# A hybrid recurrent decoder on eight cores: the feed-forward's convolution state is copied by ScalarE instead of GpSimd

**Profile.** One profiled execution on the slowest core, in us unless ns is written; L12 is line 12 of the kernel. 1 busy time (PEld: TensorE's weight loads), 2 busy tenths in 40 slices (PEclk: granted clock), 3 DMA queues, 4 the chain that ended last, 5 costly groups with the idle time before them and its releaser, 6 DMA issues.

```text
span 2473.2 us, 39025 instructions; the slowest of 8 cores (2460.0 to 2473.2 us)
## 1 busy us (share of the span) xinstructions
PE 2096.9 (85%) x14772; PEld 1138.8 (46%) x14772; DVE 1812.2 (73%) x3258; ACT 1359.5 (55%) x2572; POOL 535.1 (22%) x1205
## 2 busy tenths in 40 slices
PE   3788763668898899999987888897899899999994
PEld 2566522324443344444444665665444344444442
DVE  3566689975344899999995655654435799999996
ACT  3667742254433865666655656554443666665665
POOL 1244320001110231222221232221111222222210
PEclk9888985679999999999997999998999999999996
DMA  9111200136996312330435212115989303302104
GB/s 192 57 52 52 52 5 1 26 56 97 159 119 100 52 17 36 52 51 2 60 48 95 61 52 61 61 35 81 172 120 134 63 1 52 52 13 40 27 1 153
DMA packets 157228, 158.18 MB, mean 64 GB/s; under 512 B 9184, under 2 KB 128368, under 8 KB 157040
## 3 DMA queue, kind: packets, MB, share of 16 engines
q0 software_dynamic: 97296, 101.25, 29.4%
q1 hardware_dynamic: 59744, 54.45, 7.5%
HBM read 228.89 MB, written 28.02 MB: 104 GB/s over the span
## 4 chain that ended last, share of the span: by engine, by line
PE 58%; DVE 23%; ACT 10%; issue 4%; DMA 3%; POOL 1%; DVEq 0%; SPq 0%; POOLq 0%; ACTq 0%
PE bank L487 19%; PE bank L1280 9%; PE bank L506 8%; PE bank L889 5%; PE bank L1041 4%; PE bank L1685 3%; PE bank L1325 3%; DVE s_cc L584 3%; DVE s_x L611 2%; DMA s_x_kt<-kTc 2%; PE bank L334 2%; DVE s_cc L586 2%; ACT s_f_sq L316 1%; DVE s_c_S L1420 1%; DVE s_x_h L342 1%
## 5 line engine op out<-in xcount | busy, mean ns | idle before, releaser
L487 PE MATMUL bank<-s_f_h,s_wup 128*128 128x512 bf16 (+1 forms) x3520 | 640.6, 343 | 16.2 <-DVE s_x L611 13.8
L487 PEld LDWEIGHTS bank<-s_f_h,s_wup 128*128 128x128 bf16 x3520 | 296.4, 98 | 354.7 <-DVE s_x L611 16.3
L553 ACT COPY s_ext<-bank 128x512 f32<-128x512 f32 (+1 forms) x440 | 222.4, 505 | 233.1 <-PE bank L487 233.0
L506 PE MATMUL bank<-s_yb,s_wdn 128*128 128x512 bf16 (+1 forms) x1760 | 332.3, 346 | 18.8 <-ACT s_cc L556 17.0
L556 ACT ACTIVATE s_cc<-bank,s_cb,s_cw 128x512 f32<-128x512 f32 (+1 forms) x440 | 313.8, 715 | 0.0
L584 DVE SCALAR_TENSOR_TENSOR s_cc<-s_ext,s_cw,s_cc 128x512 f32<-128x512 f32 (+1 forms) x440 | 287.2, 653 | 21.0 <-ACT s_cc L556 18.7
L586 DVE SCALAR_TENSOR_TENSOR s_cc<-s_ext,s_cw,s_cc 128x512 f32<-128x512 f32 (+1 forms) x440 | 289.7, 658 | 15.7
L451 POOL COPY s_tail<-s_ext 128x2 f32<-128x2 f32 x352 | 122.9, 349 | 644.8 <-ACT s_ext L553 643.2
L506 PEld LDWEIGHTS bank<-s_yb,s_wdn 128*128 128x128 bf16 x1760 | 149.1, 99 | 193.1 <-ACT s_cc L556 25.4
L611 DVE TENSOR_TENSOR s_x<-s_x,bank 128x512 f32<-128x512 f32 x384 | 233.5, 681 | 0.0
L564 ACT ACTIVATE s_sa<-s_cc 128x512 f32<-128x512 f32 (+1 forms) x220 | 122.4, 556 | 134.1 <-DVE s_cc L586 133.3
(11 more groups left out here) (417 smaller groups left out, 3347.2 us busy)
## 6 DMA issues: line engine op xcount, KB each, us to landing
s_wup<-ffn_up POOLq DMA_DIRECT2D x20, 1024.0 KB, 14.0
s_x_kt<-kTc POOLq DMA_DIRECT2D x32, 512.0 KB, 20.2
s_x_vt<-vc POOLq DMA_DIRECT2D x32, 512.0 KB, 17.3
s_wdn<-ffn_dn POOLq DMA_DIRECT2D x10, 1024.0 KB, 21.4
s_x<-xT SPq DMA_DIRECT2D x8, 1024.0 KB, 25.2
s_wkv<-wkv POOLq DMA_DIRECT2D x8, 1024.0 KB, 19.2
s_c_sl<-st_gla SPq DMA_DIRECT2D x32, 256.0 KB, 2.9
gla_s<-s_c_sl SPq DMA_DIRECT2D x32, 256.0 KB, 2.2
```

What stands on the lines that cost most here:

```text
L487: i = pe(T.matmul(ps[:, :n], f_wup[r][:, k, half, 128 * j:128 * j + 128], f_h[ti][:, k, :], start=(k == 0), stop=(k == KD - 1)))
L506: i = pe(T.matmul(ps[:, :n], f_wdn[r][:, j, 128 * oc:128 * oc + 128], f_yb[si % 2][:, j, :n], start=(j == 0), stop=(j == gs - 1)))
L553: act(A.copy(ev[:, :, 2:L + 2], pv)).then_inc(*ext_ok.done(l, si, j, half))
```

**Old kernel.**

| | before |
|---|---|
| measured time, median of 3 runs | 2472.59 us (2471.73 to 2719.95) |
| profiled execution, its own time | 2475.0 us |
| its span, slowest core | 2473.2 us |
| spans of the eight cores | 2460.0 to 2473.2 us |
| mean granted TensorE clock | 0.924 to 0.929 |
| busy PE / VectorE / ScalarE / GpSimd | 2096.9 / 1812.2 / 1359.5 / 535.1 us |
| chain of waits: PE / VectorE / ScalarE / GpSimd | 58% / 23% / 10% / 1% |

**Reference program.**

```python
def conv_ffn(h, w_up, conv_w, conv_b, w_down, prev):
    L = h.shape[1]
    up = h @ w_up
    ext = jnp.concatenate([prev.astype(up.dtype), up], axis=1)
    c = conv_b + conv_w[0] * ext[:, 0:L]
    for j in range(1, CONV_W):
        c = c + conv_w[j] * ext[:, j:j + L]
    a, b = jnp.split(c, 2, axis=-1)
    y = (jax.nn.silu(a) * b).astype(h.dtype)
    return y @ w_down, ext[:, L:]
```

**Patch.** The two state copies of each chunk and half move from GpSimd's program to ScalarE's. The copy in stands ahead of ScalarE's wait for the bank. The copy out stands between ScalarE's copy of the bank and its first tap, and reads the last two columns from the bank, not from `ext`. GpSimd keeps the weight loads, which now have no copies between them.

```diff
-    pre_ok = sg("ffn_pre", pool)
-    post_ok = sg("ffn_post", pool)
+    pre_ok = sg("ffn_pre", act)
+    post_ok = sg("ffn_post", act)
...
     def pool_ffn(l):
-        pool.wait_ge(tail0_ok.at(l))
         for si, (g, ti) in enumerate(ffn_steps):
-            s0, n, smp = tl512[ti]
-            nseq, L = (NSEQ_S, LS) if smp else (1, n)
-            for j, half, c, q in ffn_chunks(si):
-                ev = f_ext[q % 4][:, :nseq * (L + 2)].rearrange("p (s l) -> p s l", s=nseq)
-                if q >= 4:
-                    pool.wait_ge(tap0_ok.at(l, *ffn_order[q - 4][:3]))
-                if smp:
-                    pool.wait_ge(ld_conv.at(l, "all"))
-                    pool(G.tensor_copy(ev[:, :, 0:2], f_cst[:, c, :, :])).then_inc(*pre_ok.done(l, si, j, half))
-                else:
-                    if ti > 0:
-                        pool.wait_ge(post_ok.at(l, si - 1, j, half))
-                    pool(G.tensor_copy(ev[:, :, 0:2], f_tail[:, c:c + 1, :])).then_inc(*pre_ok.done(l, si, j, half))
-                pool.wait_ge(ext_ok.at(l, si, j, half))
-                if smp:
-                    pool(G.tensor_copy(f_cso[:, c, :, :], ev[:, :, L:L + 2])).then_inc(*post_ok.done(l, si, j, half))
-                else:
-                    pool.wait_ge(pre_ok.at(l, si, j, half))
-                    pool(G.tensor_copy(f_tail[:, c:c + 1, :], ev[:, :, L:L + 2])).then_inc(*post_ok.done(l, si, j, half))
...
             if q >= 4:
                 o = ffn_order[q - 4]
                 act.wait_ge(tap0_ok.at(l, *o[:3]))
-                act.wait_ge(post_ok.at(l, *o[:3]))
+            act.wait_ge(ld_conv.at(l, "all") if smp else tail0_ok.at(l))
+            if ti > 0 and not smp:
+                act.wait_ge(post_ok.at(l, si - 1, j, half))
+            last = f_cst[:, c, :, :] if smp else f_tail[:, c:c + 1, :]
+            act(A.copy(ev[:, :, 0:2], last)).then_inc(*pre_ok.done(l, si, j, half))
             act.wait_ge(up_ok.at(l, si, groups[g][1] - 1, 1) if smp else up_ok.at(l, si, j, half))
             act(A.copy(ev[:, :, 2:L + 2], pv)).then_inc(*ext_ok.done(l, si, j, half))
+            act.wait_ge(pre_ok.at(l, si, j, half))
+            act(A.copy(f_cso[:, c, :, :] if smp else f_tail[:, c:c + 1, :], pv[:, :, L - 2:L])).then_inc(*post_ok.done(l, si, j, half))
             if q >= 4:
                 act.wait_ge((silu_ok if half == 0 else y_ok).at(l, o[0], o[1]))
```

**Effect.** The kernel needs nearly the same time, 0.42% more.

| | before | after |
|---|---|---|
| median time | 2472.44 us | 2481.61 us |
| ratio after to before, 95% interval | | 1.0042 (1.0029 to 1.0055) |
| profiled execution's span, slowest core | 2473.2 us | 2481.7 us |
| spans of the eight cores | 2460.0 to 2473.2 us | 2464.9 to 2481.7 us |
| busy ScalarE / GpSimd | 1359.5 / 535.1 us | 1429.0 / 316.9 us |

What follows compares the result with a forecast made beforehand. The prediction took feed-forward to be bound by TensorE and summed -3 + 9 + 4 = 10 us over the 2472.6 measured. Likeliest was 2481 us, between 2465 and 2508, with 0.90 for a change within 2%.

Steps and rivals of the forecast that it cites:

- Two copies of a half enter that loop: 0.2 us per pair: 64-token tile, ScalarE-VectorE loop through the SiLU: two small copies add 0.2 us per pair, 44 pairs in both layers, 9 us.
- GpSimd's copies off the chain: Feed-forward: removing 440 GpSimd copy pairs, off the chain save about one 64-token step in two, wins perhaps 3 us.
- In full tiles the sum is zero: Full tiles: four copies, 0.4 us, fit into ScalarE's 0.75 us wait for VectorE per 3.7 us pair, costing nothing.
- Up to the first 64-token tile 4 us in all: First column group, where ScalarE also squares and normalises: three full steps per layer cost, say, 4 us after slack.
- 1.6 us a step: First column group: 16 copies cost each full step up to 1.6 us on ScalarE, before slack.
- 17.0 us that TensorE waited for ScalarE: First column group: TensorE waits for ScalarE's bank releases, 17.0 of 18.8 us idle before the down-projection.
- -3 + 9 + 4 = 10: Whole kernel: 3 us won on GpSimd, 9 lost in the 64-token loop, 4 in first groups; 10 us slower.
- The rival: Full tiles: copies hold ScalarE 0.25 us or more, pair over 4 us, about 2530 us; over 2% slower, chance 0.08.

**Why the prediction came out right, and where its terms did not.**

The main cause of the slowdown is the place of the copies in the 64-token tile. There ScalarE and VectorE run in a loop: SiLU, copy of the bank, first tap on ScalarE, two taps on VectorE, next SiLU. The change set an in-copy and an out-copy between SiLU and first tap, and the pair of chunks grew from 1.40 to 1.57 us. VectorE's additions come behind the tile's taps and free the banks for TensorE's next up-projection, so every group grew, mostly by 0.69 us. That is 6.9 of the 8.9 us by which the two feed-forwards grew; the other 2.0 came with the full tiles' copies in the first group of each layer. With the 64-token tile's copies alone back on GpSimd the groups were at 85.94 to 86.22 us as before; with the full tiles' alone back there they stayed at 86.62 us; with all copies kept on ScalarE but moved out of that loop they fell to 86.16 us.

Point by point:

- The time. Forecast were 2481 us and a change of less than 2%; 2481.61 us came, 9.2 us over the median before, where 10 had been summed. Both feed-forwards, by TensorE's timelines, account for 8.9 us; what is left up to the ratio's 10.4 us lies within its interval and is assigned to nothing.
- "Two copies of a half enter that loop: 0.2 us per pair", 9 us in all. The mechanism held. The pair grew by 0.16 to 0.17 us, as VectorE's own work (1.40 us a pair, without idle time before) had hidden the first 0.05 us, and the ten group distances grew by 6.4 us together; with the 0.3 and 0.2 us at the ends of the layers it is 6.9 us. The term was about 2 us too large.
- GpSimd's copies off the chain, "perhaps 3 us won". This step failed: the groups show at most 0.5 us won. Before, four groups took 0.27 us more than the others (86.20 against 85.93 us); they grew by 0.42 to 0.65 us where the others grew by 0.69, which leaves 0.5 us together. The pair of 1.68 us in one tile of the second layer, in which GpSimd's copies stood in the chain of waits and which the prediction took for GpSimd's, is there after the change too, at 1.80 us, when GpSimd copies nothing; why VectorE starts late in it stays open. With the full tiles' copies alone away from GpSimd, not one of the first nine groups got shorter by more than 0.1 us. The chain of waits before does name a GpSimd copy in ordinary pairs of the 64-token tile too, one that ends at 1147.73 us on core 2, where VectorE's next tap begins; but the copy that fills this tap's state columns had ended at 1146.82 us. An end that falls together with a start is not yet a wait.
- "In full tiles the sum is zero". Held: with the full tiles' copies alone on ScalarE the pair stayed at 3.69 us, ScalarE's wait fell from 0.75 to 0.45 us, and the groups were unchanged.
- "Up to the first 64-token tile 4 us in all". The direction held: here the copies cost as load on ScalarE, which squares and normalises there too, and neither place of the copies nor what was done with the 64-token tile changed it by more than 0.1 us (93.74 to 93.85 us with the full tiles' copies on ScalarE, 92.82 with them on GpSimd). But it was 1.0 us per layer, 2.0 in all: on one core of the first layer, TensorE was 0.7 us late in the first tile's down-projection, 0.55 us late at the second tile's, and 1.0 us late at the fourth tile's up-projection; so most of the 1.6 us a step that ScalarE was expected to get was absorbed. Of the 17.0 us that TensorE waited for ScalarE ahead of down-projections before, which the prediction gave to the first groups, 11.9 lie there; the rest is in the layers' last groups.
- So the sum was -3 + 9 + 4 = 10, and the two costs measured 6.9 and 2.0 us with whatever was won already in them, 8.9 us together: costs put too high made up for a gain that was hardly there. The closeness of the total is partly luck, and so is the match of 2481 with 2481.61 us, since the sum itself gave 2482.6.
- The rival, small copies that hold ScalarE for 0.25 us and push the pair of a full tile past TensorE's slack, did not come: a small copy takes 172 to 212 ns from start to end, but the next instruction starts 0.05 to 0.12 us behind it, and the full tiles' pair stayed at 3.69 us.

The Trainium skill, "ScalarE: Activation LUTs", section "What ACT_TABLE_LOAD costs", gives an ACTIVATE with immediate scale and bias as 186 ns plus 0.833 ns per element and says that ACTIVATEs overlap by about 93 ns back to back. Taken for a copy, that is an estimate of 188 ns for two columns and of 213 ns for 32. The trace agrees for the copies from SBUF (187 and 212 ns in the mean), and those from the bank are a little shorter (172 and 187 ns).

**What to carry to other kernels.**

An instruction's price on an engine that has spare time depends on its place: ask whether it stands between the arrival of another engine's result and the one thing that this other engine waits for. Where small work has to move to such an engine, put it behind the instruction that the other engine waits for, or ahead of the wait for its result. And judge the smallest tile by itself: there, with the copies in it, the way from one engine to the other and back set the pace, not the busy share of either, and 176 copies in it cost 6.9 us where 704 in the large tiles cost 2.0.

**What the hardware showed that was not expected.**

GpSimd's two-column copies out of `ext` took 349 ns in the mean before, but singly between 0.18 and 0.74 us on core 2, which shows what made them long (start us, duration us):

```profile
1073.04 0.75 DVE L584 SCALAR_TENSOR_TENSOR s_cc<-s_ext,s_cw,s_cc 128x512 f32<-128x512 f32 x1
1073.30 0.53 POOL L451 COPY s_tail<-s_ext 128x2 f32<-128x2 f32 x1 [0.81 <-ACT s_ext L553]
...
1084.13 0.68 DVE L605 TENSOR_TENSOR s_x<-s_x,bank 128x512 f32<-128x512 f32 x1
...
1084.31 0.18 POOL L451 COPY s_tail<-s_ext 128x2 f32<-128x2 f32 x1
```

The first copy starts in the middle of a tap and ends at 1073.83 us, 0.04 us behind it. So it is throughout: between 880 and 1240 us and between 2000 and 2360 us of this core, 220 of the 260 such copies started during a tap or a multiplication, and every one of them ended 0.03 to 0.06 us behind that instruction. The 17 that started during an addition of a bank to `x` took 0.18 to 0.19 us, like the 23 that started beside no VectorE instruction. Yet VectorE's taps on 512 columns took 746 and 752 ns before and 747 and 752 ns after, when GpSimd had no copies any more; the first of the two after:

```profile
L570 DVE SCALAR_TENSOR_TENSOR s_cc<-s_ext,s_cw,s_cc 128x512 f32<-128x512 f32 x352 | 262.8, 747 | 20.9 <-ACT s_cc L542 20.4
```

So, by the durations, GpSimd alone paid for running beside VectorE. The Trainium skill, "GPSIMD Engine Reference", section "8. Key points", says that GpSimd shares its SBUF interfaces with VectorE and contends with instructions that have two SBUF inputs. The trace agrees: the taps and the multiplication have two such inputs, the addition of a bank has one.

The last group of the second layer, in which ScalarE squares for the final norm and TensorE waits for it, takes different times on the cores of one and the same run: after the change six cores took 67.7 to 67.8 us and two 66.0 to 66.1. The granted clock differs there. Two cores show it, in windows around the first final-norm matmuls; the columns are the stretch, its length, then busy time of PE, PEld, DVE, ACT and POOL, the granted clock, and DMA. The kernel before, core 5, where the group took 67.06 us:

```profile
2404.50:2408.10 3.60, 0.00 (x1) 0.01 (x1) 3.50 (x7) 3.58 (x8) 0.00 (x0) 0.79 0.00 0
2408.10:2409.50 1.40, 1.40 (x4) 0.57 (x5) 1.40 (x3) 1.24 (x1) 0.00 (x0) 0.50 0.00 0
```

With the 64-token tile's copies alone on GpSimd, core 6, where it took 65.85 us:

```profile
2405.40:2409.00 3.60, 0.01 (x1) 0.01 (x1) 3.50 (x7) 3.58 (x8) 0.00 (x0) 1.00 0.00 0
2409.00:2410.40 1.40, 1.40 (x7) 0.67 (x8) 1.40 (x3) 1.24 (x1) 0.00 (x0) 0.95 0.00 0
```

In the first, the clock was 0.79 in the 3.6 us of waiting and 0.50, the lower level of 1.2 GHz, when the matmuls began. In the second it was still 1.00 of 2.4 GHz in the wait and 0.95 in the first 1.4 us of matmuls, so that seven ran in them instead of four. The wait is equally long, and as cores of one kernel differ in the same way, this is not laid to the change; what moves the moment of the fall was not tested.
